# Weights stored tile by tile, channel-mixer pieces of 4, 4, 3, 3, 4, 4 tiles, and a split start of the last down products, in a macaron decoder layer on eight cores

## The edit

There are three parts. The host stores the gate and up weights piece by piece, the later adaLN weights in blocks of 256 columns, and the q, k, v, u, B and C weights tile by tile, so that what one load brings to a partition is contiguous in HBM; the loads' sizes and destinations stay as they are. The third and fourth piece have 3 and 3 tiles in place of 2 and 4, and since a piece may now have an odd number of tiles, the gate and up banks alternate by the running count of products and no longer by the tile's place in the piece. In the last unit of runs 1 and 2, both products of the first row tile go through all feature tiles but the last in two banks, before the wait for the last `hid` tile; then each gets its last matmul.

```diff
-PIECES = [(0, 4), (4, 4), (8, 2), (10, 4), (14, 4), (18, 4)]
+PIECES = [(0, 4), (4, 4), (8, 3), (11, 3), (14, 4), (18, 4)]
...
+RING_COLS = np.concatenate([np.arange(c, c + 128) for cols in
+                            [(3072 + (g * 4 + h) * 128, (g * 4 + h) * 128, 1536 + (g * 4 + h) * 128) for g, h in HEADS] +
+                            [(4608 + fc * 128, 6656 + fc * 128, 5632 + fc * 128) for fc in range(KC)] for c in cols])
...
-    wada_d = din("w_ada", [D, 7 * D])
+    wada2_d = din("w_ada2", [D, D])
+    stage_d = din("w_ada38", [128, 6, 4, 2048])
...
-    ffn_d = ((din("ffn1_w_gate", [D, DFF]), din("ffn1_w_up", [D, DFF]), din("ffn1_w_down", [DFF, D])),
-             (din("ffn2_w_gate", [D, DFF]), din("ffn2_w_up", [D, DFF]), din("ffn2_w_down", [DFF, D])))
-    win_d = din("w_in", [D, INW])
+    ffn_d = ((din("ffn1_w_gate", [128, KC * DFF]), din("ffn1_w_up", [128, KC * DFF]), din("ffn1_w_down", [DFF, D])),
+             (din("ffn2_w_gate", [128, KC * DFF]), din("ffn2_w_up", [128, KC * DFF]), din("ffn2_w_down", [DFF, D])))
+    ring_d = din("w_in_ring", [128, NHEAD + KC, 3, KC * 128])
+    win_d = din("w_in_gates", [D, INW - 7680])
...
                 elif kind == "gate":
                     u, j = units[key[0]], key[1]
                     if first_of_second(u) and j < 2:
-                        sem, m = last_on[j % 2]
+                        sem, m = last_on[(n - 1) % 2]
                         pe.wait_ge(S[sem], m)
                     elif n > 2:
                         pe.wait_ge(S["silu"], n - 2)
@@ -1211,24 +1213,25 @@
                         weights_in(u, "wg", j, k)
                         if u.q == 0 and j == 0:
                             row_ready(u, k)
-                        t = mm(pss[j % 2][:, 0:u.n], gu_weights(u, 0, j, k), turned(u, k), k == 0, k == KC - 1)
+                        t = mm(pss[(n - 1) % 2][:, 0:u.n], gu_weights(u, 0, j, k), turned(u, k), k == 0, k == KC - 1)
                     t.then_inc(S["gate"], 1)
                 elif kind == "up":
                     u, j = units[key[0]], key[1]
                     if first_of_second(u) and j < 2:
-                        sem, m = last_on[2 + j % 2]
+                        sem, m = last_on[2 + (n - 1) % 2]
                         pe.wait_ge(S[sem], m)
                     elif n > 2:
                         pe.wait_ge(S["hid"], n - 2)
                     for k in range(KC):
                         weights_in(u, "wu", j, k)
-                        t = mm(pss[2 + j % 2][:, 0:u.n], gu_weights(u, 1, j, k), turned(u, k), k == 0, k == KC - 1)
+                        t = mm(pss[2 + (n - 1) % 2][:, 0:u.n], gu_weights(u, 1, j, k), turned(u, k), k == 0, k == KC - 1)
                     t.then_inc(S["up"], 1)
                 elif kind == "down":
                     u, t4, hf = units[key[0]], key[1], key[2]
                     bank = down_bank(u, n)
+                    split = u.final and u.q == NP - 1 and u.run > 0
                     if t4 == 0 and hf == 0:
-                        pe.wait_ge(S["hid"], at["up", u.ix, u.nj - 1])
+                        pe.wait_ge(S["hid"], at["up", u.ix, u.nj - 1 - split])
                         if u.first and u.loaded:
                             pe.wait_ge(S["scale"], at["scale", u.run, u.p, u.nj - 1])
                     if first_of_second(u) and 2 * t4 + hf < 4:
@@ -1239,9 +1242,17 @@
                         pe.wait_ge(S["xadd"], n - 4)
                     elif n > 3:
                         pe.wait_ge(S["xadd"], n - 3)
-                    for j in range(u.nj):
+                    for j in range(u.nj - 1 if split and t4 == 0 else u.nj):
                         t = mm(pss[bank][:], hid[u.hb][:, j, t4 * 128:(t4 + 1) * 128], WD[u.s][:, j, hf * 512:(hf + 1) * 512],
                                j == 0, j == u.nj - 1)
+                    if split and t4 == 0:
+                        if hf == 0:
+                            continue
+                        pe.wait_ge(S["hid"], at["up", u.ix, u.nj - 1])
+                        for h in range(2):
+                            mm(pss[down_bank(u, n - 1 + h)][:], hid[u.hb][:, u.nj - 1, 0:128], WD[u.s][:, u.nj - 1, h * 512:(h + 1) * 512],
+                               False, True).then_inc(S["down"], 1)
+                        continue
                     t.then_inc(S["down"], 1)
...
-                    tt(out=hid[u.hb][:, j, 0:u.n], in0=pss[2 + j % 2][:, 0:u.n], in1=sgb[j % 2][:, 0:u.n], op=ALU.mult).then_inc(S["hid"], 1)
+                    tt(out=hid[u.hb][:, j, 0:u.n], in0=pss[2 + (n - 1) % 2][:, 0:u.n], in1=sgb[(n - 1) % 2][:, 0:u.n], op=ALU.mult).then_inc(S["hid"], 1)
...
-                    pool.dma_start(out=stage[c4 % 2], in_=kp(wada_d[:, (j - 2) * D + c4 * 256:(j - 2) * D + (c4 + 1) * 256])).then_inc(DS[n], 16)
+                    pool.dma_start(out=stage[c4 % 2], in_=stage_d[:, j - 3, c4].rearrange("p (k n) -> p k n", k=KC)).then_inc(DS[n], 16)
...
-                    c = slice(u.j0 * 128, (u.j0 + u.nj) * 128)
-                    pool.dma_start(out=W[u.s][:, 2 * q:2 * q + 2, 0:u.nj * 128], in_=kp(w[q * 256:(q + 1) * 256, c])).then_inc(DS[n], 16)
+                    c, w_n = KC * u.j0 * 128, u.nj * 128
+                    pool.dma_start(out=W[u.s][:, 2 * q:2 * q + 2, 0:w_n],
+                                   in_=w[:, c + 2 * q * w_n:c + (2 * q + 2) * w_n].rearrange("p (k n) -> p k n", k=2)).then_inc(DS[n], 16)
...
-                    c0 = ring_cols[i][j]
-                    pool.dma_start(out=ring[i % 3][j], in_=win_v[:, :, c0:c0 + 128]).then_inc(DS[n], 16)
+                    pool.dma_start(out=ring[i % 3][j], in_=ring_d[:, i, j].rearrange("p (k n) -> p k n", k=KC)).then_inc(DS[n], 16)
...
+    tiled = lambda w, n: np.ascontiguousarray(w.reshape(KC, 128, -1, n).transpose(1, 2, 0, 3))
+    pieces = lambda w: np.concatenate([tiled(w[:, j0 * 128:(j0 + nj) * 128], nj * 128).reshape(128, -1) for j0, nj in PIECES], axis=1)
...
-        "w_ada": np.ascontiguousarray(wada[:, 2 * D:]),
+        "w_ada2": np.ascontiguousarray(wada[:, 2 * D:3 * D]),
+        "w_ada38": tiled(wada[:, 3 * D:], 256).reshape(128, 6, 4, 2048),
...
-        "ffn1_w_gate": w_gu[0], "ffn1_w_up": w_gu[1], "ffn1_w_down": sq("ffn1_w_down"),
-        "ffn2_w_gate": sq("ffn2_w_gate"), "ffn2_w_up": sq("ffn2_w_up"), "ffn2_w_down": sq("ffn2_w_down"),
-        "w_in": sq("w_in"), "w_attn_branch": sq("w_attn_branch"), "w_conv_branch": sq("w_conv_branch"),
+        "ffn1_w_gate": pieces(w_gu[0]), "ffn1_w_up": pieces(w_gu[1]), "ffn1_w_down": sq("ffn1_w_down"),
+        "ffn2_w_gate": pieces(sq("ffn2_w_gate")), "ffn2_w_up": pieces(sq("ffn2_w_up")), "ffn2_w_down": sq("ffn2_w_down"),
+        "w_in_ring": np.ascontiguousarray(
+            w_in[:, RING_COLS].reshape(KC, 128, NHEAD + KC, 3, 128).transpose(1, 2, 3, 0, 4).reshape(128, NHEAD + KC, 3, -1)),
+        "w_in_gates": np.ascontiguousarray(w_in[:, 7680:]),
+        "w_attn_branch": sq("w_attn_branch"), "w_conv_branch": sq("w_conv_branch"),
```

More of the change, by code:

```diff
@@ L716, in build_nc @@
     cvs_d = nc.dram_tensor("cvs", [128, KC, 512], BF16).ap()
-    win_v = win_d.rearrange("(k p) n -> p k n", p=128)
     st = ExitStack()
@@ L849, in programs @@
                 for s in range(3)]
-        ring_cols = [(3072 + (g * 4 + h) * 128, (g * 4 + h) * 128, 1536 + (g * 4 + h) * 128) for g, h in HEADS]
-        ring_cols += [(4608 + fc * 128, 6656 + fc * 128, 5632 + fc * 128) for fc in range(KC)]
         oc = [A[:, 8192 + tb * 6144:8192 + (tb + 1) * 6144] for tb in range(4)]
@@ L1883, in gpsimd @@
                 elif kind == "blk2":
-                    pool.dma_start(out=blk2, in_=kp(wada_d[:, 0:D])).then_inc(DS[n], 16)
+                    pool.dma_start(out=blk2, in_=kp(wada2_d)).then_inc(DS[n], 16)
                 elif kind == "xh":
@@ L1998, in gpsimd @@
                         pool.wait_ge(DS["h2h0"], 16)
-                        pool.dma_start(out=wg_all[:, 1, 0:4], in_=kp(win_d[0:512, 8704:9728])).then_inc(DS[n], 16)
+                        pool.dma_start(out=wg_all[:, 1, 0:4], in_=kp(win_d[0:512, 1024:2048])).then_inc(DS[n], 16)
                         continue
@@ L2008, in gpsimd @@
                         pool.wait_ge(S["projqk"], total["projqk"])
-                    pool.dma_start(out=wg_all[:, int(b)], in_=kp(win_d[:, 7680 + 1024 * b:8704 + 1024 * b])).then_inc(DS[n], 16)
+                    pool.dma_start(out=wg_all[:, int(b)], in_=kp(win_d[:, 1024 * b:1024 * b + 1024])).then_inc(DS[n], 16)
                 elif kind == "wk":
                     i, = key
-                    c = 8704 + 256 * i
+                    c = 1024 + 256 * i
                     if i == 0:
@@ L2208, in _host_inputs @@
     sq = lambda name: np.ascontiguousarray(np.asarray(inputs[name], dtype=np.float32)[0])
+    w_in = sq("w_in")
     col = lambda v: np.ascontiguousarray(v.reshape(KC, 128).T)
+    tiled = lambda w, n: np.ascontiguousarray(w.reshape(KC, 128, -1, n).transpose(1, 2, 0, 3))
```

(1 more changed line is left out.)

## The computation

```python
D_MODEL, D_FF, HEAD_DIM = 1024, 2816, 128
DILATED_CONFIGS = ((128, 1), (512, 4), (2048, 16))
IN_SIZES = (1536, 1536, 1536, 1024, 1024, 1024, 1024, 1024)  # q k v u B C gate_attn gate_conv

def swiglu(h, w_gate, w_up, w_down):
    return (jax.nn.silu(h @ w_gate) * (h @ w_up)) @ w_down

def hybrid_mixer(h, w_in, ...):
    proj = h @ w_in
    q, k, v, u, b_gate, c_gate, g_attn, g_conv = jnp.split(proj, IN_SPLITS, axis=-1)
    ...  # RMS-normed q and k, 3 groups of 4 heads, dilated band attention, merged by softmax denominators
    y_attn = o.reshape(B, S, ATTN_OUT) @ w_attn_branch
    ...  # conv3 over C * u, times B
    y_conv = (b_gate * conv) @ w_conv_branch
    merged = jax.nn.sigmoid(g_attn) * y_attn + jax.nn.sigmoid(g_conv) * y_conv
    return merged @ w_out

def reference(x, c, w_ada, b_ada, ...):
    mod = jax.nn.silu(c) @ w_ada[l] + b_ada[l]
    sh1, sc1, gt1, sh2, sc2, gt2, sh3, sc3, gt3 = jnp.split(mod, 9, axis=-1)
    h = modulate(rms_norm(x, norm_ffn1[l]), sh1, sc1)
    x = x + 0.5 * gt1 * swiglu(h, ffn1_w_gate[l], ffn1_w_up[l], ffn1_w_down[l])
    h = modulate(rms_norm(x, norm_mix[l]), sh2, sc2)
    x = x + gt2 * hybrid_mixer(h, w_in[l], ...)
    h = modulate(rms_norm(x, norm_ffn2[l]), sh3, sc3)
    x = x + 0.5 * gt3 * swiglu(h, ffn2_w_gate[l], ffn2_w_up[l], ffn2_w_down[l])
    return x
```

## Baseline

| | |
|---|---|
| time, median of 3 runs | 2204.35 us (2201.93 to 2207.89) |
| time of the profiled execution | 2212.34 us |
| its span, slowest core (7) | 2210.5 us |
| spans of cores 0 to 7 | 2167.1, 2191.8, 2202.9, 2190.9, 2169.5, 2187.5, 2206.9, 2210.5 us |

### Profiler output for the unedited kernel

How to read it: one execution, slowest core, us unless ns; L and a number is a source line. 1 busy time by engine, 2 the same in 40 slices (tenths; PEclk the granted TensorE clock), 3 DMA queues, 4 the chain that set the end, 5 groups by cost and what they waited for, 6 DMA issues and landing times.

```text
span 2210.5 us, 34067 instructions; the slowest of 8 cores (2167.1 to 2210.5 us)
## 1 busy us (share of the span) xinstructions
PE 2125.6 (96%) x11302; PEld 1022.8 (46%) x11302; DVE 1024.6 (46%) x1833; ACT 610.2 (28%) x1069; POOL 494.5 (22%) x608
## 2 busy tenths in 40 slices
PE   2999999998999999997999999999999999999999
PEld 1444444443444444443555555444444544444444
DVE  0364544346544454453455454566434454454444
ACT  2601111124111101134777777322121211111111
POOL 2120211015221021132646456310001221010100
PEclk9999999999999999998999999999999999999999
DMA  9664554028674486278434434961301455052402
GB/s 189 142 74 51 78 75 56 3 57 199 131 92 47 44 102 127 44 174 74 52 46 50 51 45 54 130 74 18 74 24 35 107 92 65 6 72 38 58 39 105
DMA packets 245216, 165.52 MB, mean 75 GB/s; under 512 B 168368, under 2 KB 223792, under 8 KB 242864
## 3 DMA queue, kind: packets, MB, share of 16 engines
q0 software_dynamic: 140656, 127.95, 38.7%
q1 hardware_dynamic: 104384, 35.31, 8.4%
HBM read 207.92 MB, written 19.92 MB: 103 GB/s over the span
## 4 chain that ended last, share of the span: by engine, by line
PE 88%; DMA 4%; SPq 2%; issue 2%; POOL 1%; DVE 1%; ACT 1%; POOLq 0%; ACTq 0%; DVEq 0%
PE ps L1114 87%; SPq L2118 2%; DMA Dw<-ffn_gate_up 2%; DMA B<-C 1%; DMA B<-B 1%; POOL C L2047 1%; DMA A<-Dw 1%; DMA B<-Dw 0%; DVE B L1649 0%; SPq L2137 0%; POOL rstd L2042 0%; DVE A L1660 0%; PE ps L1163 0%; ACT C L1480 0%; DMA Dw<-ffn_w_up 0%
## 5 line engine op out<-in xcount | busy, mean ns | idle before, releaser
L1114 PE MATMUL ps<-B,Dw 128*128 128x512 bf16 (+3 forms) x6144 | 1314.5, 370 | 33.0 <-DVE Dw L1705 12.3
L1114 PEld LDWEIGHTS ps<-B,Dw 128*128 128x128 bf16 x6144 | 595.9, 98 | 679.0 <-issue 53.7
L1506 ACT ACTIVATE E<-ps 128x512 f32<-128x512 f32 (+1 forms) x264 | 152.7, 578 | 1113.0 <-PE ps L1114 1099.3
L1114 PE MATMUL ps<-Dw,E 128*128 128x512 bf16 x1960 | 443.2, 379 | 5.7 <-DVE A L1660 3.4
L1655 DVE TENSOR_TENSOR E<-ps,E 128x512 bf16<-128x512 f32 (+1 forms) x256 | 170.8, 667 | 584.4 <-PE ps L1114 568.8
L1660 DVE TENSOR_TENSOR A<-ps,A 128x512 f32<-128x512 f32 x552 | 372.3, 688 | 80.4 <-PE ps L1114 78.8
L1114 PEld LDWEIGHTS ps<-Dw,E 128*128 128x128 bf16 x1960 | 187.3, 98 | 245.4 <-issue 30.3
L1955 POOL DMA_DIRECT2D Dw<-ffn_w_gate x60 | 42.5, 708 | 414.2 <-PE ps L1114 414.2
L1114 PE MATMUL ps<-B,C 128*128 128x512 bf16 (+1 forms) x512 | 114.1, 366 | 0.9 <-DVE Dw L1853 0.9
L1686 DVE CAST Dw<-ps 128x480 bf16<-128x480 f32 (+2 forms) x88 | 47.4, 554 | 133.5 <-PE ps L1114 119.6
L2054 POOL TENSOR_TENSOR Dw<-Dw,E 128x512 bf16<-128x512 bf16 x64 | 74.0, 1156 | 71.2 <-ACT Dw L1535 70.8
(11 more groups left out here) (110 smaller groups left out, 1306.1 us busy)
## 6 DMA issues: line engine op xcount, KB each, us to landing
Dw<-w_in POOLq DMA_DIRECT2D x60, 256.0 KB, 9.0
Dw<-ffn_w_down POOLq DMA_DIRECT2D x58, 256.0 KB, 6.4
C<-w_ada POOLq DMA_DIRECT2D x26, 512.0 KB, 9.7
Dw<-ffn_w_gate POOLq DMA_DIRECT2D x48, 256.0 KB, 5.5
Dw<-ffn_w_up POOLq DMA_DIRECT2D x48, 256.0 KB, 5.9
out<-A SPq DMA_DIRECT2D x15, 512.0 KB, 2.6
A<-xh POOLq DMA_DIRECT2D x3, 2048.0 KB, 31.2
A<-xo POOLq DMA_DIRECT2D x3, 2048.0 KB, 11.2
```

The costliest lines, as they stand in the source:

```text
L1114: return pe.matmul(out, lhsT=lhsT, rhs=rhs, start=first, stop=final)
L1506: act.activation(out=sgb[b][:, 0:w], in_=pss[b][:, 0:w], func=AF.Silu).then_inc(S["silu"], 1)
```

## Expected

The prediction took the kernel to be bound by TensorE, busy for 96% of the span. Its terms, 10 + 6 + 2 = 18 us, gave 2186 us, with a range of 2174 to 2198 us.

## On the chip

Change in run time: -0.75%.

The kernel after takes 2187.8 us, the median of its runs, against 2204.9 us for the kernel before in the same comparison: ratio 0.9925, 95% interval 0.9909 to 0.9942, or 16.5 us of 2204.9. The ratio is an estimate of its own and not the quotient of the two medians, which lie 17.1 us apart. In some executions the cores of one die run at a lower granted clock and take longer, as cores 0 to 3 did in the profiled execution of the kernel after (clock 0.92 to 0.94, spans to 2303.8 us), so all times and spans are from undisturbed dies. The rows after are from core 7, with a span of 2179.0 us against 2210.5 before.

The account below looks back on a forecast made before the run.

Parts of the forecast that it names:

- the piece of two tiles: Down matmuls of the 2-tile piece, held back by VectorE's adds: about 1.0 us per unit in runs 0 and 1, 10 us overall.
- the split: Ends of runs 1 and 2: six matmuls, 1.3 us, move ahead of a wait of at most 3.6 us, gaining 2 us.
- The layout's 6 us: V transposes near 1030 us, a 12.3 us wait: larger packets take back 5 us, plus 1 or 2 at other stretches.
- The danger that the forecast named: Norm transposes after runs 0 and 1: denser, earlier loads lengthen each by some 12 us, about 2210 us; chance of slower 0.05.

Follow-up runs that it names:

- run 0: Not a follow-up run: a stretch inside the kernel, the channel mixer over the halo rows; it has no measured time or ratio of its own.
- run 2: Not a follow-up run: a stretch inside the kernel, over the own rows, after the token mixer; the prediction gives it one more bank.
- run 1: Not a follow-up run: a stretch inside the kernel, between run 0 and run 2, that begins between 540 and 572 us in the six profiles.

## Looking back

### Why the prediction was right on the total, and where its steps stand

The forecast was 2186 us, 18 us less, made of 10 us for the piece of two tiles, 6 us for transposes delayed by small weight packets, and 2 us for the split. Measured were 2187.8 us and 16.5 us less.

**The main cause is the piece of two tiles, and its size was nearly right.** With only the pieces changed, from 4, 4, 2, 4, 4, 4 tiles to 4, 4, 3, 3, 4, 4, the median span of the six cores that run the common program fell by 9.1 us, from 2188.8 to 2179.7. The reason is that a down product of two matmuls (2 x 0.216 = 0.43 us) is quicker than VectorE's add (0.61) that frees its bank, while three matmuls (0.65) are not. In the trace before, a unit's sixteen down matmuls take 4.52 us in run 0 (the channel mixer over the halo rows), 4.52 - 16 x 0.216 = 1.06 us too long. In run 2 (the own rows, after the token mixer) a product may be four ahead of the adds and not three, and they take 3.92, 0.46 too long (PE timeline of before, run 2):

```profile
1941.57 4.09 PE L1114 MATMUL ps<-Dw,E 128*128 128x512 bf16 x16
1945.49 7.07 PE L1114 MATMUL ps<-B,Dw 128*128 128x512 bf16 x32
```

Eight units at 1.06 and four at 0.46 are 10.3 us. With three tiles nothing of it is left: twenty-four matmuls take 5.18 us, 0.216 each, in run 0. What hid it in the page before is that most of it stands as busy time: the list of waits put only 3.4 us on those adds (0.4 after), and it took the start of the next gate product to see the rest.

**The split did what was expected, but the row cited for it was the wrong one.** The split lets TensorE begin the last unit's down products before VectorE has written the last tile of `hid`, the product of gate and up that they read. Before, TensorE stood still for 0.92 us between the last up product and the first down product of runs 1 and 2. Here is the end of run 1 on core 5 before, then on core 7 after:

```profile
964.74 7.96 PE L1114 MATMUL ps<-B,Dw 128*128 128x384 bf16 x48
973.62 5.34 PE L1114 MATMUL ps<-Dw,E 128*128 128x512 bf16 x24 [0.92 <-DVE E L1655]
```

```profile
958.92 7.96 PE L1116 MATMUL ps<-B,Dw 128*128 128x384 bf16 x48
966.72 5.37 PE L1116 MATMUL ps<-Dw,E 128*128 128x512 bf16 x24
```

The gap is gone, and so is the one at the end: 2 x 0.92 = 1.8 us, near the 2 forecast. The forecast took as its evidence a wait of 3.6 us for the same operation of VectorE. That one lies at 962.44 us on core 7, a unit earlier, ahead of an up product. VectorE ran its list in order and stood for 7.3 us at the modulation of the normed rows, which waited for their transposes; `hid` came behind it (timeline of before, core 7):

```profile
958.76 2.93 DVE L1649 TENSOR_SCALAR B<-B,cols 128x512 bf16<-128x512 bf16 x6 [7.32 <-DMA B<-Dw]
961.62 0.68 DVE L1655 TENSOR_TENSOR E<-ps,E 128x512 bf16<-128x512 f32 x1
...
962.44 1.46 PE L1114 MATMUL ps<-B,Dw 128*128 128x384 bf16 x8 [3.58 <-DVE E L1655]
```

The split cannot reach that wait. Pieces and split together took 12.9 us off the common cores, 3.8 more than the pieces alone; the two gaps account for 1.8 of it, and the rest was compared across different runs of before and has no row.

**The layout's 6 us is the step that does not stand as put.** It was argued that small packets delay the loads, that the loads delay the transposes of V, and that this costs TensorE 12.3 us, of which 5 would come back. Larger packets did shorten most loads: by the median, one of the sixty ring loads (the token mixer's weights) lands in 5.4 us in place of 6.6 on core 5 and in 5.6 in place of 9.0 on core 7, but in 6.9 after 6.7 on core 6. The Trainium skill, "DMA: Bandwidth & Descriptors", section "Why small descriptors are slow (HBM only)", says that each packet carries a fixed cost, so that small ones waste more. The trace agrees in direction: with 60% fewer packets for the same bytes the queue's share fell from 38.7 to 33.0%. But the cores as a rule were not waiting for loads. The layout alone brought the median span of the common cores down by 1.0 us in one comparison and by 1.3 in another, and taking it out of the finished kernel left that span where it was (2176.2 against 2176.7).

What it could bring lies in the tail. In the profile of before three of the six common cores waited 9.6 to 12.3 us behind the V transposes and the other three at most 1.2; the time is that of the slowest core, so such a wait counts in full, and on core 7 it cost 15.3 us with the low clock behind it. No run shows that the layout ends it. That the total came out near the forecast is therefore luck in part: the pieces and the split account for 12.9 us on the common cores, with 12 forecast, and the other 3.6 of the 16.5 are not accounted for. They may be waits of the kernel before, which took 2204.9 us in the comparison that was forecast; but of that comparison only one execution of it was profiled, so this is not shown. In a later comparison it took 2195.8 us and the whole change 2183.7, a gain of 12.1 by the medians and of 15.2 by the ratio, while the common cores gained 12.4.

The danger that the forecast named, loads that land on the transposes of the normed rows after runs 0 and 1 and lengthen each by some 12 us, is not seen in this size, and not with the new layout only. In six profiles, of the whole change and of parts of it, the slowest core waits for `hid` behind such transposes as run 1 begins: 8.9, 6.4 and 4.6 us with the new layout, 4.5, 3.3 and 3.1 us with the ring or all weights in the old one, where a core that was not the slowest waited up to 6.5.

**What stays open.** Whether the layout ended the wait of 12.3 us is not shown. Before, the median ring load landed in 6.5 to 6.7 us on five common cores, of which two had the long wait too, and in 9.0 on core 7, all in the same layout, so small packets alone don't explain the wait. With the whole change but the ring weights in their old layout no common core had the wait; with the pieces alone one had 2.4 us of it. With the layout alone and the old pieces none had it either. Nothing in these runs brought the wait back, so its cause could not be tried.

### What to carry to other kernels

Where products are drained bank by bank, compare the length of a product with that of the operation that frees its bank, unit by unit: a short remainder piece falls below it even if all the others lie well above, and an even cut (3 and 3 in place of 2 and 4) removed the loss here (24 matmuls in 24 x 0.216 us). Measure such a unit from its first matmul to the first of the next product, since the pauses inside may be shown as busy: here 3.4 of some 10 us stood in the list of waits. In a program on several cores read the same wait on all of them before pricing it: here a wait of 9.6 to 12.3 us on three cores of six was paid in full, and was 2.4 us at most in six later profiles, of the whole change and of parts of it. Price a wait with the work behind it: on core 7 the 12.3 us cost 15.3, as the granted clock had fallen.

### What was not expected

- Cutting the packets of the GpSimd queue from 140,656 to 56,176 and its share of the DMA engines by 5.7 points moved the median common core by about 1 us: after the opening TensorE's waits were hardly for those loads.
- In the profile of one execution the same wait was 12.3, 9.6 and 9.8 us on three cores and at most 1.2 us on the other three that run the same program.
- With the layout alone the slowest core of the profile still waited 8.9 us behind transposes, at another place.
